# Half blocks for gates and modulation, a column-wise end of the experts, and stores issued by ScalarE

**Trace summary.** The page is one execution under the profiler, slowest core; times in us unless marked ns, Lnnn a source line. Parts: engine busy times, 40 slices in busy tenths (PEclk is TensorE's granted clock), DMA queues, the critical chain, the costliest instruction groups (busy, mean ns, idle before and its releaser), DMA issues.

```text
span 1234.1 us, 15944 instructions
## 1 busy us (share of the span) xinstructions
PE 1081.6 (88%) x6379; PEld 798.0 (65%) x6379; DVE 668.3 (54%) x1175; ACT 420.5 (34%) x1003; POOL 223.0 (18%) x207
## 2 busy tenths in 40 slices
PE   7999999689896855566699999999898999999987
PEld 6998754456674311132287987886677798788666
DVE  4977866334944100010363456678785345667875
ACT  5767531246643100000355213214334521321422
POOL 0000011411201000000211232232541123223240
PEclk9999999899997967888899999999999999999999
DMA  8541335899179999999964263352332426335210
GB/s 261 205 154 69 137 104 170 277 353 347 60 309 341 413 422 421 421 421 421 352 157 172 69 210 137 137 176 100 138 143 87 172 69 209 137 136 175 101 66 35
DMA packets 94683, 255.57 MB, mean 207 GB/s; under 512 B 9873, under 2 KB 16322, under 8 KB 82322
## 3 DMA queue, kind: packets, MB, share of 16 engines
q1 hardware_dynamic: 90844, 250.92, 55.3%
q0 software_dynamic: 1152, 3.06, 1.0%
q10 hardware_dynamic: 2614, 0.59, 0.3%
HBM read 251.70 MB, written 2.59 MB: 206 GB/s over the span
## 4 chain that ended last, share of the span: by engine, by line
PE 56%; DMA 17%; DVE 17%; ACT 6%; issue 2%; SPq 2%; POOL 1%; ACTq 0%; DVEq 0%; POOLq 0%
PE bank L794 52%; DMA ring<-in_w_gate_dram 6%; DVE ring_r L2277 4%; PE bank L803 3%; DMA ring<-in_w_ada_dram 3%; DVE acc L2401 3%; DMA bias<-in_w_up_dram 2%; DMA ring<-in_w_up_dram 2%; DMA ring<-in_w_down_dram 2%; SPq L714 2%; ACT ring L1713 1%; DVE ring L2414 1%; ACT L1713 1%; ACT xT L1713 1%; ACT oa L1713 1%
## 5 line engine op out<-in xcount | busy, mean ns | idle before, releaser
L3136 POOL CAST w_hi_r<-ring 128x1024 fp32r<-128x1024 f32 x136 | 151.3, 1141 | 623.1 <-DMA ring<-in_w_in_dram 253.2
L2277 DVE TENSOR_TENSOR ring_r<-ring,w_hi_r 128x1024 fp32r<-128x1024 f32 x136 | 184.8, 1388 | 52.0 <-POOL w_hi_r L3136 52.0
L794 PE MATMUL bank<-ring_r,xT_hi 128*128 128x512 f32 (+2 forms) x448 | 172.1, 384 | 0.0
L794 PE MATMUL bank<-w_hi_r,xT_hi 128*128 128x512 f32 (+1 forms) x368 | 148.0, 402 | 6.8 <-DVE xT_r L2282 3.6
L794 PE MATMUL bank<-w_hi_r,xT_r 128*128 128x512 f32 (+1 forms) x368 | 141.9, 386 | 0.0
L794 PE MATMUL bank<-ring,xsT 128*32 128x512 f32 x320 | 76.2, 782 | 24.0 <-DMA bias<-in_w_up_dram 8.4
L2401 DVE SCALAR_TENSOR_TENSOR acc<-raw,cols,acc 128x256 f32<-128x256 f32 x216 | 86.8, 477 | 16.5 <-ACT acc L1713 16.3
L794 PEld LDWEIGHTS bank<-ring_r,xT_hi 128*128 128x128 f32 x448 | 85.0, 190 | 14.4
L794 PEld LDWEIGHTS bank<-w_hi_r,xT_hi 128*128 128x128 f32 x368 | 69.5, 189 | 31.6 <-issue 9.3
L794 PE MATMUL bank<-xT,ring 128*128 128x256 f32 x384 | 84.5, 380 | 0.0
L794 PEld LDWEIGHTS bank<-xT,ring 128*128 128x128 f32 x384 | 72.7, 190 | 10.3 <-issue 0.6
(11 more groups left out here) (424 smaller groups left out, 2166.5 us busy)
## 6 DMA issues: line engine op xcount, KB each, us to landing
ring<-in_w_in_dram SPq DMA_DIRECT2D x38, 2048.0 KB, 8.0
ring<-in_w_ada_dram SPq DMA_DIRECT2D x12, 2048.0 KB, 9.3
ring<-in_w_gate_dram SPq DMA_DIRECT2D x24, 1024.0 KB, 20.9
ring<-in_w_down_dram SPq DMA_DIRECT2D x20, 1024.0 KB, 26.4
ring<-in_w_out_dram SPq DMA_DIRECT2D x8, 2048.0 KB, 8.1
ring<-in_w_up_dram SPq DMA_DIRECT2D x16, 1024.0 KB, 26.0
bias<-in_w_up_dram SPq DMA_DIRECT2D x6, 1024.0 KB, 26.0
ring<-in_w_in_dram SPq DMA_DIRECT2D x4, 1024.0 KB, 12.8
```

The source lines that it names most:

```text
L794: return release(nc.tensor.matmul(o, lhsT, rhs, start=start, stop=stop))
L2277: tt(lo, raw_, hi.bitcast(F32), ALU.subtract).then_inc(lo_done.sem, lo_done.one("piece"))
L3136: nc.gpsimd.tensor_copy(hi, raw_).then_inc(hi_done.sem, hi_done.one("piece"))
```

**Starting point.**

| | before |
|---|---|
| median of 3 runs | 1234.38 us (1232.15 to 1236.17) |
| the profiled execution's own time | 1235.95 us |
| its span in the profile | 1234.1 us |
| TensorE (PE) busy | 1081.6 us (88%) |
| VectorE (DVE) busy | 668.3 us (54%) |
| ScalarE (ACT) busy | 420.5 us (34%) |
| DMA moved | 255.57 MB, mean 207 GB/s |
| chain that ended last | PE 56%, DMA 17%, DVE 17%, ACT 6% |

**Task.**

```python
def hybrid_mixer(n, w_in, ...):
    proj = jnp.einsum('bld,dp->blp', n, w_in)
    conv_in, gates, scal = jnp.split(proj, [CONV_CH, CONV_CH + GATE_CH], axis=-1)
    ...
    g_gate, z = jnp.split(gates.astype(F32), [GDN_WIDTH], axis=-1)
    ...
    o_gdn = rms_norm(o_fw + o_bw, gdn_norm_w) * jax.nn.silu(g_gate.reshape(Bsz, L, gh, GDN_HEAD_DIM))
    ...
    y = y.reshape(Bsz, L, SSD_WIDTH) * jax.nn.silu(z)
    ...
    return jnp.einsum('blm,md->bld', mixed, w_out)

def expert_choice_ffn(n, w_router, w_gate, w_up, w_down):
    ...
    a = jnp.einsum('becd,edf->becf', xs, w_gate)
    u = jnp.einsum('becd,edf->becf', xs, w_up)
    y = jnp.einsum('becf,efd->becd', jax.nn.silu(a) * u, w_down) * vals[..., None].astype(n.dtype)
    return jax.vmap(lambda yb, ib: jnp.zeros((L, D), yb.dtype).at[ib.reshape(-1)].add(yb.reshape(-1, D)))(y, idx)

# second block, once for each of its two layers
    mod = c_act @ w_ada[l] + b_ada[l]
    shift, scale, gate = [m[:, None, :] for m in split_cols(mod, (D, D, D))]
```

**Patch.**

- The gate and modulation blocks are loaded as halves of 4 of the 8 contraction tiles (1 MB), in four half slots that are the halves of slots 0 and 1. The order of the halves is new: modulation rows 0 and 1 stand among the gate halves, the first of them is loaded only when the round trip ahead of the solve is over (`blocks_in`), and row 2 only when the one behind it is over (`inv_in`, `inv_back`).
- The second half of the last gate block (8 of its 16 matmuls) is held in its slot and multiplied between the first levels of the inverses, where rows 0 and 1 were. The rest of the rows are spread over the heads' loop as (2, 3, 4), (5, 6, 7), (8, 9, 10), (11), where they were (2, 3), (4, 5, 6), (7, 8, 9), (10, 11).
- ScalarE issues the store of each row itself, where SyncE did between its loads.
- The last group's second half of `w_down` is loaded in two column halves of all four experts, where it was two pairs of experts with all columns; column half 0 is finished, copied out and combined before column half 1 is multiplied. VectorE and ScalarE take the quarters in that order.
- Some semaphores are joined (`bias_table`, `squares_out`), and natural-layout copies 4 to 12 use three banks in turn.

```diff
+GATES_AND_ROWS = [("gate", 0, 0), ("gate", 0, 1), ("gate", 1, 0), ("gate", 1, 1), ("rows", 0, 0), ("rows", 0, 1),
+                  ("rows", 1, 0), ("gate", 2, 0), ("rows", 1, 1), ("gate", 2, 1), ("gate", 3, 0), ("gate", 3, 1)] \
+    + [("rows", n, c) for n in range(2, N_ADA) for c in range(2)]
...
-    plan = [("w_in", 0, 0, DK, n * COLW, COLW) for n in range((CONV_CH + GATE_CH) // COLW)]
-    for l in range(L2):
-        plan += [("w_ada_2", l, 0, DK, n * COLW, COLW) for n in range(3 * D // COLW)]
+    plan = [("w_in", 0, 0, DK, n * COLW, COLW) for n in range(CONV_BLOCKS)]
+    for kind, n, c in GATES_AND_ROWS:
+        if kind == "gate":
+            plan.append(("w_in", 0, c * DK // 2, DK // 2, (CONV_BLOCKS + n) * COLW, COLW))
+        else:
+            l, at = divmod(n * COLW, 3 * D)
+            plan.append(("w_ada_2", l, c * DK // 2, DK // 2, at, COLW))
...
-        plan += [("w_down", pair, k, FF // P // 2, 0, D) for k in (0, FF // P // 2) for pair in pairs]
+        plan += [("w_down", pair, 0, FF // P // 2, 0, D) for pair in pairs]
+        if g < NE // EG - 1:
+            plan += [("w_down", pair, FF // P // 2, FF // P // 2, 0, D) for pair in pairs]
+        else:
+            four = tuple(range(g * EG, (g + 1) * EG))
+            plan += [("w_down", four, FF // P // 2, FF // P // 2, c, COLW) for c in (0, COLW)]
...
+                if n == FIRST_ROWS_HALF:
+                    sp.wait_ge(blocks_in, 32)
+                if n == NEXT_ROWS_HALF:
+                    sp.wait_ge(inv_in, 16 * QN)
+                    sp.wait_ge(inv_back, 16 * QN)
...
-                if 0 <= n - n_ada - 2 < N_ADA:
-                    m = n - n_ada - 2
-                    sp.wait_ge(ada_act.sem, m + 1)
-                    sp.dma_start(ada_store[4 * m:4 * m + 4, :], ntmp[0:P:32, m % 2, :]).then_inc(ada_out[m % 2], 16)
...
+            def rows_half(n, c):
+
+                w, b = take("w_ada_2"), bank[3 if n < EARLY_ROWS else 6]
+                if c == 0:
+                    if n == 0:
+                        pe.wait_ge(front_act.sem, front_act.at("c"))
+                        pe.wait_ge(nat_out.sem, 4)
+                    else:
+                        pe.wait_ge(ada_act.sem, n)
+                    if n == EARLY_ROWS:
+                        pe.wait_ge(gate_act.sem, 7)
+                for k in range(KH):
+                    last = mm(b[32 * k:32 * k + 32, :], ccol[:, KH * c + k:KH * c + k + 1].to_broadcast([P, 32]), w[:, k, :], c == 0, c == 1)
...
-            gate_block(2)
+            rows_half(0, 0)
+            rows_half(0, 1)
+            rows_half(1, 0)
+            gate_half(2, 0)
+            rows_half(1, 1)
+            gate_half(2, 1)
             for i in range(9, 13):
                 nat_bank(i)
-            gate_block(3)
+            gate_half(3, 0)
...
+            last_gate = take("w_in")
             level5_first(0)
-            ada_rows(ADA_FIRST[0])
+            gate_part(3, 0, last_gate, range(KH, KH + 2))
             level5_second(0)
-            ada_rows(ADA_FIRST[1])
+            gate_part(3, 0, last_gate, range(KH + 2, DK))
             level6_first(0)
+            gate_part(3, 1, last_gate, range(KH, KH + 2))
             level6_second(0)
+            gate_part(3, 1, last_gate, range(KH + 2, DK))
+            block_read()
...
+            gi = NE // EG - 1
+            for half in range(2):
+                w = take("w_down")
+                for k in range(2):
+                    for j in range(EG):
+                        at = (2 + k) * P + j * CAP
+                        last = mm(bank[4 + half][j * CAP:(j + 1) * CAP, :], hidT[:, gi % 2, at:at + CAP], w[j][:, k, :], False, k == 1)
+                last.then_inc(ex_pe.sem, ex_pe.one(f"y{half}"))
+                block_read()
+                combine_next()
+                pe.wait_ge(*((ex_act.sem, ex_act.at("y1", 3)) if half else (ex_dve.sem, ex_dve.at("y0", 3))))
+                for t in range(TT):
+                    combine(2 * t + half, gi).then_inc(cmb_pe.sem, 1)
...
+            def rows_out(n):
+
+                if n is None:
+                    return
+                act.wait_ge(ada_pe.sem, ada_pe.at("block", n))
+                if n >= 2:
+                    act.wait_ge(ada_out[n % 2], 16 * (n // 2))
+                f(ntmp[:, n % 2, :], bank[3 if n < EARLY_ROWS else 6][:], ACT.Copy).then_inc(ada_act.sem, ada_act.one("rows"))
+                act.wait_ge(ada_act.sem, ada_act.at("rows", n))
+                act.dma_start(ada_store[4 * n:4 * n + 4, :], ntmp[0:P:32, n % 2, :]).then_inc(ada_out[n % 2], 16)
```

More of the change, by code:

```diff
@@ L415, in hybrid_kernel, with kept_by, last_users @@
         first_half = sem("first_half")
-        landed = [sem(f"landed{i}") for i in range(IN_TOKENS + 1)]
-        used = sem("used")
+        landed = [sem(f"landed{i}") for i in range(IN_HALF + 4)]
+        half_place = {IN_HALF + i: ring[i // 2][:, i % 2 * HI:(i % 2 + 1) * HI] for i in range(4)}
+        def kept_by(s):
+            return (s, IN_HALF + 2 * s, IN_HALF + 2 * s + 1) if s < 2 else (s, (s - IN_HALF) // 2) if s >= IN_HALF else (s,)
+        def last_users(n):
+            users = [max((m for m in range(n) if slot[m] == s), default=None) for s in kept_by(slot[n])]
+            return sorted(m for m in users if m is not None)
+        used, ada_used = sem("used"), sem("ada_used")
         ROW_LOADS = [("norm1_w", V_N1, 0, DK), ("norm2_w", V_N2, 0, DK), ("ssd_norm_w", V_SSD, 0, DK),
@@ L433, in parts @@
             name, i, k0, nk, c0, n = block
+            if isinstance(i, tuple) and len(i) == EG:
+                return [A[name][0, e].rearrange("(p k) n -> p k n", p=P)[:, k0:k0 + nk, c0:c0 + n] for e in i]
             if isinstance(i, tuple):
@@ L445, in block_free @@
                 return hi_read, max(h for h, part in enumerate(parts_of) if part[0] == n) + 1
-            return used, sum(block[0] not in SPLIT for block in plan[:n + 1])
+            if plan[n][0] == "w_ada_2":
+                return ada_used, sum(block[0] == "w_ada_2" for block in plan[:n + 1])
+            return used, sum(block[0] not in SPLIT and block[0] != "w_ada_2" for block in plan[:n + 1])
         hi_done, lo_done = Steps(sem("hi_done"), "piece"), Steps(sem("lo_done"), "piece")
@@ L552, in hybrid_kernel @@
         mix_gated = sem("mix_gated")
-        n_ada = next(n for n, block in enumerate(plan) if block[0] == "w_ada_2")
         out_pe = Steps(sem("out_pe"), "q")
         out_dve = Steps(sem("out_dve"), "q")
-        bias_in, load_late_rows, load_att, load_router, load_bias = sem("bias_in"), sem("load_late_rows"), sem("load_att"), sem("load_router"), sem("load_bias")
+        bias_in, load_late_rows, load_att, load_router, bias_table = sem("bias_in"), sem("load_late_rows"), sem("load_att"), sem("load_router"), sem("bias_table")
         N_ATT, N_BIAS = 1 + 1 + 4, 2
@@ L686, in _ @@
                 _, _, _, nk, _, w = plan[n]
-                if slot[n] in slot[:n]:
-                    sp.wait_ge(*block_free(max(m for m in range(n) if slot[m] == slot[n])))
+                for m in last_users(n):
+                    sp.wait_ge(*block_free(m))
+                if n == FIRST_ROWS_HALF:
[3 more added lines that the diff above has]
+                    sp.wait_ge(inv_back, 16 * QN)
                 if n == n1:
@@ L756, in take, with block_read @@
                     pe.wait_ge(landed[slot[n]], arrived(n))
+                if slot[n] in half_place:
+                    return half_place[slot[n]].rearrange("p (k n) -> p k n", k=nk)
                 if not isinstance(i, tuple):
                     return ring[slot[n]][:, 0:nk * w].rearrange("p (k n) -> p k n", k=nk)
-                halves_ = halves.get(slot[n]) or [ring[slot[n]][:, j * nk * w:(j + 1) * nk * w] for j in range(2)]
+                halves_ = halves.get(slot[n]) or [ring[slot[n]][:, j * nk * w:(j + 1) * nk * w] for j in range(len(i))]
                 return [v.rearrange("p (k n) -> p k n", k=nk) for v in halves_]
             pending = []
-            def block_read():
-                pending.append((used, 1))
+            def block_read(signal=used):
+                pending.append((signal, 1))
             def part_read():
@@ L901, in _, with gate_part @@
                 block_read()
-            def gate_tile(n, t, w):
-                if n == 0:
+            def gate_part(n, t, w, ks):
+                if ks[0] == 0 and n == 0:
                     pe.wait_ge(*((norm_act.sem, 8) if t == 0 else (lt_dve.sem, lt_dve.at("qkd", 7))))
-                elif n == 1:
+                if ks[0] == 0 and n == 1:
                     pe.wait_ge(e_act.sem, e_act.at("E", 6 + t))
-                else:
+                if ks[0] == 0 and n >= 2:
                     pe.wait_ge(gate_act.sem, 2 * (n - 2) + t + 1)
@@ L912, in gate_tile, with gate_half, rows_block @@
                         pe.wait_ge(lt_dve.sem, lt_dve.at("qkd", 6))
[L913 to L917, removed]
+                for k in ks:
```

(50 more changed lines are left out.)

104 lines of the change are left out of this document (54 added, 50 removed).

**Outcome.** The edit saved 0.66% of the run time.

The changed kernel took 1227.59 us (median of 5 runs, 1223.32 to 1229.35), the kernel before 1233.82 us in the same series (5 runs, 1232.15 to 1236.17). The ratio is 0.9934, with a 95% interval of 0.9912 to 0.9956: faster by 5.4 to 10.9 us. From its first to its last instruction the profiled execution took 1225.7 us, against 1234.1 us. On another chip the changed kernel took 1225.17 us against 1233.94 us, ratio 0.9927 (0.9907 to 0.9946).

What follows compares the result with a forecast made beforehand. DMA was taken to pace the modulation stretch (217 to 290 us) and the experts' stream. Gains of 4.5 us and 1.5 us sum to 6 us, giving 1228 us, range 1219 to 1234 us.

Steps and rivals of the forecast that it cites:

- Both terms of the sum: 4.5 us from the modulation stretch and heads' loop, 1.5 us from the experts' end, together 6 us of gain.
- The last modulation load at 281 us, the loop's end 4 to 5 us earlier: Heads' loop: last load lands some 9 us earlier, but about 4 us of head work follows; 4.5 us counted.
- Its reason: two of twelve blocks leave the DMA-paced stretch: From 217 to 290 us: 8.5 blocks at about 6.2 us pass after slots free from about 228 us, landing at 281.
- The rival: TensorE waits for the row halves and gate 2 ahead of the first level, about 1240 us: Before the inverse levels: first level some 8 us late, held matmuls delay the levels, about 1240 us; chance of slower 0.07.
- The held gate matmuls mostly fill waits: In the DMA-paced stretch: eight held matmuls need no load and mostly fill TensorE's waits, 13.5 us before the change.
- Half of the combination ahead of the last multiplications: 3 us less behind the last landing, 1 to 2 us more for the shorter pieces: Experts' end: 3 us less behind the last landing, 1 to 2 us more for the last 4 MB, net 1.5 us.
- ScalarE's stores and the joined semaphores count nothing: ScalarE issuing the row stores, and the joined semaphores, were given no gain or loss in the sum.

**Why the prediction was nearly right.**

The main cause of the outcome is the stretch from the first inverse level to the end of the heads' loop, where DMA paces the modulation weights: it took 74.6 us instead of 80.0 us, and with a start 0.5 us earlier that makes 5.9 of the 8.4 us between the two profiled executions. TensorE worked 3.8 us longer there (69.2 against 65.4 us) and stood idle 9.3 us less (5.4 against 14.7 us), because DMA had 1.3 MB less to bring (25.4 against 26.7 MB) and brought it faster (340 against 333 GB/s; 351 GB/s in a second profile). It comes from the early rows, the held gate half and the half slots together. With the half slots undone (two whole 2 MB slots, rows 1 and gate 2 not interleaved) the kernel took 1241.0 us against 1233.9 us of before; with rows 0 and 1 loaded and multiplied late and the last gate half not held it took 1231.6 us against 1235.6 us; the changed kernel, on the chip of the whole slots, took 1225.2 us against 1233.9 us. The rest comes from finishing the last experts by column halves.

- **The total.** Forecast were 1228 us and 6 us of gain; measured were 1227.6 us, 6.2 us by the medians and 5.4 to 10.9 us by the ratio's interval. The traces put it at the upper side: 8.4 us between the profiled executions. Both terms of the sum were too small by the traces (4.5 us where 5.9 us was measured, 1.5 us where 2.6 to 3 us was), so part of the agreement of the medians is luck.
- **The last modulation load at 281 us, the loop's end 4 to 5 us earlier.** It landed at 280.3 us instead of 289.9 us. From there to the first ScalarE copy behind the loop it took 11.0 us instead of 7.3 us, since the last row now stands ahead of more head work: 9.6 - 3.7 = 5.9 us. The landing was right within 1 us, and the head work about right (3.7 us for about 4 us); the loop's end came 5.9 us earlier, somewhat more than forecast.
- **Its reason: two of twelve blocks leave the DMA-paced stretch.** This is the step that was too simple. Two blocks are 4.2 MB, but DMA moved only 1.3 MB less in the stretch; the first of them had been loaded ahead of it in the kernel before too (issued at 199.9 us). At 333 GB/s 1.3 MB are some 4 us; the rest of the 5.4 us is the higher rate. The higher rate goes with the half slots: with whole slots, rows still early, it was 327 GB/s for the same 25.3 MB (77.2 us), with half slots 340 and 351 GB/s. With the half slots, all twelve row blocks multiplied in the stretch and no held gate work, DMA moved the 26.7 MB of before at 357 and 360 GB/s; the stretch took 74.9 and 74.2 us, and TensorE waited 7.0 and 6.4 us for rows. The changed kernel's two profiles show 74.6 and 72.0 us, with waits of 4.7 and 3.3 us. So with half slots in place, moving the two blocks out did not by itself make the stretch measurably shorter: the change lies between 0.4 us longer and 2.9 us shorter, and two profiles of the changed kernel differ by 2.6 us. What it did give was the start: by half blocks and with the rows late the first level began at 221.4 or 222.8 us, in the changed kernel at 216.7 us. There ScalarE has no tile of the last gate block to copy ahead of the return loads of the inverses, and no row load runs beside them. The late starts also gave the row loads 4 to 6 us of lead, so how much of the 357 and 360 GB/s is due to the half slots alone stays open.
- **The rival: TensorE waits for the row halves and gate 2 ahead of the first level, about 1240 us.** The change as made does not do this: TensorE was busy for 49.9 of the 53 us from 163 to 216 us. With whole slots it did exactly that, with the first level 10.6 us later and 1241.0 us. What averts it is that a slot is free again after half a block, together with the interleaving of rows and gates; the two were not tried apart.
- **The held gate matmuls mostly fill waits.** They do not. They took 9.1 us of TensorE's time in the stretch, where rows 0 and 1 had taken 5.6 us: 3.5 us more. The waits for rows fell by 8.8 us (13.5 to 4.7). 8.8 - 3.5 = 5.3 us is the stretch's gain of 5.4 us. Both times hold some clock: in the second profile of the changed kernel the held part was 1.2 us shorter at the full clock, and row 1 in the kernel before took 3.64 us at a granted clock of 0.50, where other rows take 1.92 us.
- **The round trip of the inverses.** It was not in the sum. Its first leg, from SBUF to HBM, took 3.7 us instead of 4.9 us, with less beside it: DMA moved 107 GB/s from 203 to 214 us, where it had moved 221 GB/s from 203 to 215 us. The whole trip, from 204.2 to 214.4 us before and 205.1 to 213.9 us after, is 1.4 us shorter. In the profiled pair 0.9 us of it went to a front that ran that much later.
- **Half of the combination ahead of the last multiplications: 3 us less behind the last landing, 1 to 2 us more for the shorter pieces.** From the end of the wait for the last down weights to the second block's first long run it took 28.4 us instead of 32.7 us, so 4.3 us; with the old end put back it took 31.8 us. Ahead of it, seven profiles with column halves took 0.8 us more than three with pairs; the profiled pair differed by 1.4 us. The net is 2.6 to 3 us where 1.5 us was forecast: the term behind the landing was too small, and the price of the shorter pieces at the lower edge of what was forecast or below it. TensorE's clock has a part in it (last section). The times of the runs did not resolve this part: with the old end the ratio was 0.9932, with the new one 0.9934 and 0.9927.
- **ScalarE's stores and the joined semaphores count nothing.** For the stores nothing else was found: alone in the kernel before, they gave a ratio of 1.0006 (0.9987 to 1.0025), and with SyncE's stores the changed kernel had a stretch of 72.2 us, where it had 72.0 us with ScalarE's. The semaphores were not tried.

**What to carry to other kernels.**

When weights of blocks with little work (1.9 us for 2 MB here) pass through slots shared with blocks of much work (14 us), moving them earlier paid here only where slots came free fast enough: with half slots and the kinds interleaved 1225.2 us, with whole slots 1241.0 us, as the load time of the small block was waited out. Hold back some matmuls whose weights are already there for a stretch that DMA paces, but count their time (9.1 us here): only what falls into waits is free. Look at what an early load displaces: count the bytes that leave the stretch, not the blocks that are multiplied elsewhere. At the end of a DMA-bound stream, cut the last load so that its first part can be carried through to the output while the second still flies.

**What the runs showed of the hardware.**

TensorE's clock added to the price of the last wait. Granted clock (PEclk) in windows of the kernel before, then of the changed kernel (columns: window, its length, busy us of PE, PEld, DVE, ACT and POOL with their instructions, PEclk, DMA share, GB/s):

```profile
588.00:597.70 9.70, 5.40 (x36) 1.49 (x30) 0.00 (x0) 0.00 (x0) 0.00 (x0) 0.94 1.01 411
597.70:604.00 6.30, 6.30 (x32) 1.55 (x32) 0.69 (x1) 0.00 (x0) 0.88 (x1) 0.55 1.05 392
604.00:606.00 2.00, 2.00 (x9) 1.01 (x6) 0.00 (x0) 1.78 (x2) 2.00 (x3) 1.00 1.05 402
```

```profile
582.50:593.20 10.70, 9.42 (x56) 2.79 (x56) 2.10 (x4) 1.51 (x4) 0.00 (x0) 1.00 1.05 387
593.20:597.00 3.80, 3.80 (x21) 1.40 (x22) 1.26 (x2) 2.55 (x8) 0.00 (x0) 1.00 1.05 389
```

Before, TensorE idled 4.3 us, and its last 32 down records then ran at a mean clock of 0.55, mostly the lower level of 1.2 GHz, in 6.4 us. Cut in columns, its gaps were 0.6 and 0.7 us, the clock stayed at 1.00 (2.4 GHz), and twice 16 records took 1.92 us each: 3.8 us. With the old end put back into the changed kernel the gap was 4.4 us, the clock 0.68, and the 32 records took 5.3 us, so equal gaps did not cost the same. With both column halves awaited first the gap was 6.1 us, the clock 0.50, and the first 16 records took 3.64 us. The Trainium skill, TensorE: Matmul & The Clock Gate, section "Part 1: The HAM clock gate (the "warmup" mystery)", says that the throttled state is the default and activity releases it. The rows fit: the clock was low behind the gap of 4.3 us, and at 1.00 again in the window from 604 to 606 us, behind 6.3 us of work.

The windows also give the price of shorter pieces: in the last 10 us or so ahead of the final landing DMA moved 387 GB/s with column halves and 411 GB/s with pairs, with its engines busy throughout (shares of 1.05 and 1.01). For the 4.2 MB of the last half of `w_down` that is 10.8 against 10.2 us, an estimate from these rates.

Equal code had a stretch of 74.6 us in one profile and 72.0 us in another, and the clock goes with it. Five profiles share the code from the early rows to the end of the stretch, but for who issues the stores. Each begins the stretch behind an idle time of 2.1 to 2.3 us on TensorE:

| profile | clock in the first 3.5 us | first gate part, us | PE busy, us | stretch, us |
|---|---|---|---|---|
| changed | 0.65 | 3.17 | 69.2 | 74.6 |
| changed, old experts' end | 0.65 | 3.15 | 70.7 | 75.6 |
| changed, both columns first | 0.70 | 2.86 | 69.4 | 75.2 |
| changed, another chip | 1.00 | 1.98 | 67.9 | 72.0 |
| changed, SyncE stores | 1.00 | 1.99 | 67.6 | 72.2 |

The three with the lowered clock took 74.6 to 75.6 us, the two without 72.0 and 72.2 us. So a short idle time ahead of DMA-paced work met a lowered clock in some executions and not in others, and the stretch was some 3 us longer with it; 1.3 to 3.1 us of that is TensorE's own busy time. No run set the clock alone, so that it caused the whole difference is not shown. A difference of 2 us in such a stretch between single profiles is not evidence for a change of the code.
